# Gathers of the lower expert rows moved ahead of the last store, eight gather buffers and two latent bank pairs in a conformer, attention and MoE decoder trunk

## What was changed

- The higher row is now that of the higher-numbered expert (`hot_hi`, by `expert_no`), the lower row that of the other. The lower gathers of all eight tiles go out when all stores but the last block's have landed (`lo_stored`), into eight buffers of their own; the higher ones after the last (`all_stored`). VectorE adds the lower rows ahead of `combine`, which now adds the higher rows alone.
- After layer 1 all eight higher gathers are issued together into eight buffers, and `fin` has eight buffers, laid over those of the lower rows. After layer 0 four are issued together and the others one per tile.
- The first four residual tiles are loaded back when the gate and up weights are split, the others after them.
- `w_dkv` lies elsewhere and is loaded before the last store has landed; `w_dq` is folded during the last block's down product; `shift_2` is made ahead of the gathers.
- M of even tiles uses banks 2 and 3, of odd tiles 6 and 7, and waits for the latents of two tiles back; the query part comes first.
- Each routing pass has three more VectorE operations (`numbered`, `hot`), each plan one more, and the weights two fewer.

```diff
--- before.py
+++ after.py
@@ -116,6 +116,9 @@
     return 2 + (PART_NO[part] - 1) % 4 if part in FIRST_PARTS else PART_BANK[part[0], part[2]]
...
+LATENT_BANKS = ((2, 3), (6, 7))
@@ -265,11 +268,14 @@
         masks_sum = at("masks_sum", 37136, EARLY + 1, NE)
+        expert_no = at("expert_no", 37136 + NE * (EARLY + 1), NE)
         early = at("early", 38144, 4, NE)
         tab = at("tab", 38208, N_TAB, dt=I32)
-        got = [at(f"got{n}", 21504 + D * n, D)[:] for n in range(3)] + [rt[:, 0:8, :].rearrange("p a b -> p (a b)")]
-        fin = [at(f"fin{n}", 8192 + D * n, D) for n in range(2)]
-        got_last = [at(f"got_last{n}", 11264 + D * n, D)[:] for n in range(8)]
+        got_hi = [[at(f"got_hi0{n}", 21504 + D * n, D)[:] for n in range(3)] + [rt[:, 0:8, :].rearrange("p a b -> p (a b)")],
+                  [at(f"got_hi1{n}", 20480 + D * n, D)[:] for n in range(NT)]]
+        got_lo = [[at(f"got_lo0{n}", (15360 + D * n if n < 5 else 28672 + D * (n - 5)), D)[:] for n in range(NT)],
+                  [at(f"got_lo1{n}", 11264 + D * n, D)[:] for n in range(NT)]]
+        fin = [at(f"fin{n}", 11264 + D * n, D) for n in range(NT)]
         final_row = at("final_row", 10240, D)
@@ -278,7 +284,7 @@
         xnT = [[at(f"xnT{u}{n}", 24576 + 2048 * u + 1024 * n, KD, P, dt=F32R) for n in range(2)] for u in range(2)]
-        w_dkv = at("w_dkv", 28672, KD, KVR + ROPE)
+        w_dkv = at("w_dkv", 0, KD, KVR + ROPE)
         w_dq = at("w_dq", 34816, KD, QR)
...
@@ -522,10 +529,19 @@
                     sp.dma_start(w_dq[:], a["w_dq"][0].rearrange("(k p) n -> p k n", p=P)).then_inc(aw_in[1], 16)
-                for n in range(3):
-                    sp.wait_ge(m.lo[n], (m.n_down + PIECES if n == 2 else m.n_split) + PIECES * NE)
-                for i in range(NT):
-                    sp.dma_start(xr[:, i, :], x_res[m.l][i * P:(i + 1) * P, :]).then_inc(x_back, 16)
+                for n in range(2):
+                    sp.wait_ge(m.lo[n], m.n_split + PIECES * NE)
+                for i in range(4):
+                    load_residual(m, i)
+                if m.l == 0:
+                    sp.wait_ge(m.lo[2], m.n_down + PIECES + PIECES * NE)
+                    sp.dma_start(w_dkv[:], a["w_dkv"].rearrange("(k p) n -> p k n", p=P)).then_inc(aw_in[0], 16)
+                sp.wait_ge(x_back, 16 * (NT * m.l + 4))
+                for i in range(4, NT):
+                    load_residual(m, i)
+            def load_residual(m, i):
+                sp.dma_start(xr[:, i, :], x_res[m.l][i * P:(i + 1) * P, :]).then_inc(x_back, 16)
@@ -535,8 +551,7 @@
-            sp.wait_ge(m.all_out, m.turn)
-            sp.dma_start(w_dkv[:], a["w_dkv"].rearrange("(k p) n -> p k n", p=P)).then_inc(aw_in[0], 16)
+            sp.wait_ge(m.all_out, m.all_stored)
             uq = a["w_uq"][0].rearrange("(k p) (h n) -> p k h n", p=P, h=NH)
@@ -578,14 +593,13 @@
             load_experts(m)
-            sp.wait_ge(m.all_out, m.turn)
+            sp.wait_ge(m.all_out, m.lo_stored)
             sp.dma_start(final_row[:], a["final_g"].partition_broadcast(P)).then_inc(misc_in, 16)
...
                 sp.wait_ge(f_ok, i + 1)
-                sp.dma_start(dst[i], fin[i % 2][:]).then_inc(out_done[i % 2], 16)
-            for u in range(2):
-                sp.wait_ge(out_done[u], 16 * NT // 2)
+                sp.dma_start(dst[i], fin[i][:]).then_inc(out_done, 16)
+            sp.wait_ge(out_done, 16 * NT)
@@ -644,23 +658,33 @@
-            def gather(m, i):
+            def gather(m, i, high):
+                d = (d_lo, d_hi)[high][:, i:i + 1] if m.l else route_back[:, i, 2 + high:3 + high].bitcast(I32)
+                if high and i < 4:
+                    pool.wait_ge(rows_got[i], 48 * m.l + 16)
+                elif high and m.l == 0:
+                    pool.wait_ge(m.x, m.n_x + i - 3)
+                landed = rows_got_late if high and i >= 4 and m.l else rows_got[i % 4] if high or i < 4 else rows_got_lo
+                pool.indirect_dma_start(m.got_hi[i % len(m.got_hi)] if high else m.got_lo[i], None, sorted_rows,
+                                        bass.IndirectOffsetOnAxis(ap=d, axis=0)).then_inc(landed, 16)
+            def first_gathers(m):
+                pool.wait_ge(m.all_out, m.lo_stored)
                 if m.l == 0:
                     pool.wait_ge(mine_in, 32)
-                for n in range(2):
-                    d = (d_lo, d_hi)[n][:, i:i + 1] if m.l else route_back[:, i, 2 + n:3 + n].bitcast(I32)
-                    buf = 2 * (i % m.depth) + n
-                    if i >= m.depth:
-                        pool.wait_ge(m.x, m.n_x + i - m.depth + 1)
-                    pool.indirect_dma_start(m.bufs[buf], None, sorted_rows, bass.IndirectOffsetOnAxis(ap=d, axis=0)
-                                            ).then_inc(rows_got[i % 4 if m.l else buf], 16)
+                for i in range(NT):
+                    gather(m, i, False)
+                pool.wait_ge(m.all_out, m.all_stored)
+                for i in range(len(m.got_hi)):
+                    gather(m, i, True)
...
             roots_and_scatter(layers[0])
-            pool.wait_ge(layers[0].all_out, 1)
+            first_gathers(layers[0])
@@ -668,21 +692,17 @@
-            for i in range(NT + 3):
+            for i in range(NT + 2):
                 if i < NT:
-                    gather(layers[0], i)
-                if 1 <= i <= NT:
-                    last_roots(2 * NT, i - 1)
-                if i >= 3:
-                    q_roots(i - 3)
+                    last_roots(2 * NT, i)
+                if i + 4 < NT:
+                    gather(layers[0], i + 4, True)
+                if i >= 2:
+                    q_roots(i - 2)
             roots_and_scatter(layers[1])
-            pool.wait_ge(layers[1].all_out, 2)
-            for i in range(4):
-                gather(layers[1], i)
+            first_gathers(layers[1])
             for i in range(NT):
                 last_roots(4 * NT, i)
-                if i + 4 < NT:
-                    gather(layers[1], i + 4)
@@ -925,21 +945,34 @@
                 store(total)
+                act_e.wait_ge(m.rows_in, 16 * total + 32)
+                act_e.wait_ge(m.rowsT_l, total + 1)
+                act_e.wait_ge(m.y_out, 16 * total + 16)
+                nc.scalar.activation(sm[:, 40:41], sm[:, 40:41], ACT.Copy).then_inc(m.all_out, 1)
+                if m.l == 0:
+                    act_e.wait_ge(aw_in[1], 16)
+                    act_e.wait_ge(mod_ok, 3)
+                    for k in range(KD):
+                        fold(0, k)
                 store(total + 1)
+                if m.l == 0:
+                    act_e.wait_ge(aw_in[0], 16)
+                    for k in range(KD):
+                        fold(1, k)
                 act_e.wait_ge(m.y_out, 16 * total + 32)
-                act_e.wait_ge(m.rows_in, 16 * total + 32)
+                act_e.wait_ge(m.all_out, m.lo_stored)
                 nc.scalar.activation(sm[:, 40:41], sm[:, 40:41], ACT.Copy).then_inc(m.all_out, 1)
-
-            def last_squares(m, i):
-                act_e.wait_ge(m.x, m.n_x + i + 1)
-                squares(i)
-
-            moe(layers[0])
...
                 nc.scalar.activation(w_d[0][:, k, cols_at], src, ACT.Copy, scale=gain).then_inc(split_h, 1)
+            def last_squares(m, i):
+                act_e.wait_ge(m.x, m.n_x + i + 1)
+                squares(i)
+            moe(layers[0])
...
@@ -1002,13 +1036,6 @@
-            act_e.wait_ge(aw_in[1], 16)
-            act_e.wait_ge(mod_ok, 3)
-            for k in range(KD):
-                fold(0, k)
-            act_e.wait_ge(aw_in[0], 16)
-            for k in range(KD):
-                fold(1, k)
             act_e.wait_ge(part_ps, 1)
...
@@ -1324,6 +1351,10 @@
                 ch(V.tensor_tensor(sM_all[:, c], s, mask, ALU.mult))
+                numbered, hot = rt[:, 6, 0:nt * NE], hot_hi[:, c]
+                ch(V.tensor_tensor(by_expert(numbered), by_expert(mask), each_tile(expert_no[:], nt), ALU.mult))
+                ch(V.tensor_reduce(one(0), by_expert(numbered), AX_X, ALU.max))
+                ch(V.tensor_tensor(by_expert(hot), by_expert(numbered), one(0).unsqueeze(2).to_broadcast([P, nt, NE]), ALU.is_equal))
                 dve.wait_ge(m.mask, m.mask_late if t0 else m.mask_early)
@@ -1342,7 +1373,9 @@
                 ch(V.tensor_tensor(pos_all[:, c], pos_all[:, c], mask_all[:, c], ALU.mult))
-                ch(V.tensor_reduce(pos_hi[:, t], by_expert(pos_all[:, c]), AX_X, ALU.max))
+                work = rt[:, 6, 0:(t1 - t0) * NE]
+                ch(V.tensor_tensor(work, pos_all[:, c], hot_hi[:, c], ALU.mult))
+                ch(V.tensor_reduce(pos_hi[:, t], by_expert(work), AX_X, ALU.add))
                 ch(V.tensor_reduce(pos_lo[:, t], by_expert(pos_all[:, c]), AX_X, ALU.add))
...
@@ -1534,28 +1566,55 @@
                 hidT()
+                if l == 0:
+                    for k in range(KD):
+                        fold_low(0, k)
```

(129 more changed lines are left out.)

## What the kernel has to compute

```python
def shared_kv(x, kv_in_g, w_dkv, kv_norm_g, w_ukv, cos, sin):
    ckv = rms_norm(x, kv_in_g) @ w_dkv                    # 1024 x (256 + 64)
    latent = rms_norm(ckv[..., :KV_LORA_RANK], kv_norm_g)
    k_rope = apply_rope(ckv[..., KV_LORA_RANK:], cos, sin)
    ...

def moe_ffn(h, router_w, router_b, w_gate, w_up, w_down):
    idx, w = route(h2, router_w, router_b)                # TOP_K = 2
    order = jnp.argsort(flat_e)                           # rows sorted by expert, in blocks of 128
    ...
    def expert_block(args):
        xr, e = args
        return (jax.nn.silu(xr @ w_gate[e]) * (xr @ w_up[e])) @ w_down[e]
    yb = lax.map(expert_block, (xb, blk_e)).reshape(n_rows, D)
    y = jnp.zeros((T + 1, D), h.dtype).at[buf_tok].add(yb * buf_w[:, None])[:T]

def reference(...):
    for l in range(DEPTH):                                # DEPTH = 2
        h = modulate(x, norm1_g[l], sh1, sc1)
        if l < N_A:
            mix = conformer_conv(h, ...)
        else:
            k_nope, k_rope, v = shared_kv(x, kv_in_g, w_dkv, kv_norm_g, w_ukv, cos, sin)
            cq = rms_norm(h @ w_dq[j], q_norm_g[j])       # 1024 x 384
            ...
            mix = mla_attention(q_nope, q_rope, k_nope, k_rope, v) @ w_o[j]
        x = x + g1[:, None, :] * mix
        h = modulate(x, norm2_g[l], sh2, sc2)
        x = x + g2[:, None, :] * moe_ffn(h, ...)
    return rms_norm(x, final_g)
```

## Baseline

| | |
|---|---|
| time, median of 3 | 2197.68 us (2193.51 to 2200.54) |
| the profiled execution's own time | 2199.82 us |
| its span | 2198.1 us |
| mean granted TensorE clock | 0.938 |
| TensorE busy | 1920.2 us (87%) |
| VectorE busy | 1381.0 us (63%) |
| ScalarE busy | 909.8 us (41%) |
| GpSimd busy | 123.3 us (6%) |

### Its profile

How to read it: one execution, slowest core, us unless ns; L and a number is a source line. 1 busy time by engine, 2 the same in 40 slices (tenths; PEclk the granted TensorE clock), 3 DMA queues, 4 the chain that set the end, 5 groups by cost and what they waited for, 6 DMA issues and landing times. The chain is left out here.

```text
span 2198.1 us, 26900 instructions
## 1 busy us (share of the span) xinstructions
PE 1920.2 (87%) x9153; PEld 1506.3 (69%) x9154; DVE 1381.0 (63%) x2048; ACT 909.8 (41%) x1337; POOL 123.3 (6%) x180
## 2 busy tenths in 40 slices
PE   2999998799499999996677899998994999999980
PEld 2677798455388888884666677776552888888870
DVE  4787697235766877765444656564347576758775
ACT  4421022222356766653222444443112465657651
POOL 0000010002100000000310000000003000000005
PEclk9999999899699999998788899999996999999995
DMA  6687684023667877777310000004216676759877
GB/s 222 218 291 270 249 278 176 21 61 126 239 243 294 341 292 286 292 286 262 134 58 22 7 12 17 7 7 161 78 50 259 255 286 235 301 218 370 308 265 279
DMA packets 165901, 427.28 MB, mean 194 GB/s; under 512 B 15740, under 2 KB 33409, under 8 KB 165761
## 3 DMA queue, kind: packets, MB, share of 16 engines
q1 hardware_dynamic: 137116, 319.81, 40.1%
q10 hardware_dynamic: 15274, 54.63, 6.6%
q0 software_dynamic: 13440, 51.91, 6.5%
HBM read 347.10 MB, written 79.22 MB: 194 GB/s over the span
## 5 line engine op out<-in xcount | busy, mean ns | idle before, releaser
L1425 DVE TENSOR_TENSOR w_l<-raw,w_h 128x1024 fp32r<-128x1024 f32 x392 | 453.6, 1219 | 31.1 <-ACT w_h L845 29.5
L845 ACT ACTIVATE w_h<-raw 128x1024 fp32r<-128x1024 f32 x392 | 382.9, 1048 | 154.8 <-PE ps L1750 85.5
L1750 PE MATMUL ps<-w_h,rowsT_h 128*128 128x512 f32 x768 | 306.1, 399 | 4.7 <-DVE rowsT_l L1482 4.7
L1750 PE MATMUL ps<-w_h,rowsT_l 128*128 128x512 f32 x768 | 301.5, 393 | 0.0
L1750 PE MATMUL ps<-w_l,rowsT_h 128*128 128x512 f32 x768 | 300.8, 392 | 0.0
L1750 PE MATMUL ps<-w_h,hidT_h 128*128 128x512 f32 x400 | 161.7, 404 | 12.2 <-DVE hidT_l L1486 12.2
L1750 PE MATMUL ps<-ring,hT_h 128*128 128x512 f32 x512 | 163.7, 401 | 7.2 <-DVE hT_l L1136 7.1
L1750 PEld LDWEIGHTS ps<-w_h,rowsT_h 128*128 128x128 f32 x768 | 145.4, 189 | 34.4 <-DVE rowsT_l L1482 5.5
L1750 PEld LDWEIGHTS ps<-w_h,rowsT_l 128*128 128x128 f32 x768 | 145.2, 189 | 31.5
L1750 PEld LDWEIGHTS ps<-w_l,rowsT_h 128*128 128x128 f32 x768 | 145.5, 189 | 29.2
L1750 PE MATMUL ps<-w_h,hidT_l 128*128 128x512 f32 x400 | 157.5, 394 | 0.0
(11 more groups left out here) (331 smaller groups left out, 3014.0 us busy)
## 6 DMA issues: line engine op xcount, KB each, us to landing
raw<-in_exp_w_gate SPq DMA_DIRECT2D x64, 1024.0 KB, 8.3
raw<-in_exp_w_up SPq DMA_DIRECT2D x64, 1024.0 KB, 7.6
raw<-in_exp_w_down SPq DMA_DIRECT2D x64, 1024.0 KB, 9.6
ada_t<-in_ada_wT SPq DMA_DIRECT2D x96, 512.0 KB, 5.3
rows<-sorted_rows ACTq DMA_DIRECT2D x52, 512.0 KB, 6.1
sorted_rows<-y_sb ACTq DMA_DIRECT2D x52, 512.0 KB, 6.7
sorted_rows<-rt POOLq DMA_DIRECT2D x8, 2240.0 KB, 9.7
xr<-in_x SPq DMA_DIRECT2D x16, 512.0 KB, 10.5
```

The costliest lines, as they stand in the source:

```text
L845: nc.scalar.activation(part_h[n][:, c, :], raw[n][:, c, :], ACT.Copy).then_inc(m.hi[n], 1)
L1425: V.tensor_tensor(part_l[n][:, c, :], raw[n][:, c, :], part_h[n][:, c, :].bitcast(F32), ALU.subtract).then_inc(m.lo[n], 1)
L1750: return nc.tensor.matmul(dst, w, x, start=first, stop=last)
```

## On the chip

The edit saved 2.4% of the run time.

| | before | after |
|---|---|---|
| time, median | 2198.28 us (2193.51 to 2200.54) | 2144.77 us (2144.52 to 2147.24) |
| ratio, 95% interval | | 0.9762 [0.9744, 0.9780] |
| span of the profiled execution | 2198.1 us | 2145.5 us |
| mean granted TensorE clock | 0.938 | 0.949 |

What follows compares the result with a forecast made beforehand. The prediction saw TensorE not dense in two places, between the layers (TensorE setting the latent stage's pace once waits go) and after the last expert. Terms 27 + 9 + 11 - 2 = 45 us gave 2153 us, range 2142 to 2170.

Steps and rivals of the forecast that it cites:

- Latent stage: Between the layers: a second bank pair lets M run on during TensorE's 27.5 us of waits for `cqn`; 27 us gain.
- The strongest rival: Denser middle lowers the clock in the attention behind; early gathers delay both layers' ends; 2205 us, chance of slower 0.01.
- Ahead of the stage: Before M(0): folds and lower rows done early, M(0) 17 to 18 us after landing, landing 1.5 us later; 9 us gain.
- End of the kernel: Outputs after the last expert: two VectorE operations per tile, seven steps about 18 instead of 28.8 us; 11 us gain.
- Routing: Extra routing operations on short tiles in both layers, on the path into the experts; about 2 us loss.

## Looking back

### Why the prediction of 2153 us held, which term was wrong, and where luck helped

The forecast was faster, 45 us of gain, 2142 to 2170 us; measured were 2144.77 us and 53.5 us of gain. The main cause is the second PSUM bank pair in the latent stage between the layers, where each tile's 48 matmuls with the folded weights (M) no longer wait for the latents of the tile ahead: with the pair alone added to the kernel before, the time was 2161.9 us (34.3 us less), and with it alone taken out of the changed kernel 2191.7 us (46.9 us more). The pair is worth more in the changed kernel: 8.5 of the 12.6 us between the two figures lie in this stage (84.9 us long with the pair alone, 76.4 in the changed kernel), where VectorE no longer waits for two gathers per tile. The kernel before itself took 2198.28 and 2196.24 us in the two sets of runs, and the second figure compares across them, so it may be off by some 2 us.

That the sum came so near owes something to luck. Between the two profiled executions the gain is 52.6 us. The term of the latent stage was 17.8 us too small (27 against 44.8), and three others together 12.1 us too hopeful: 9 us ahead of the stage against 4.2, 11 at the end against 8.1, a loss of 2 up to the last output of layer 0 against 6.4. With the latent term right and the others as forecast, the sum would have been 63 us and the forecast 2135 us, below its own range.

**Latent stage, forecast 27 us, measured 44.8: the step that failed.** The forecast took the 27.5 us of TensorE's recorded waits as all that could be saved, and priced the matmuls at the 93.0 us that they had been busy. That they were waits for the single bank pair was right: with one pair put back into the changed kernel, they came to 27.6 us again, and the stage to 121.3 us. But they also lowered the clock of what stood behind them. The granted clock of the kernel before over one tile, the wait with the transposes, then the two halves of M:

```profile
1099.80:1105.10 5.30, 1.63 (x15) 1.39 (x13) 2.53 (x9) 4.36 (x13) 3.33 (x7) 0.99 0.15 27
1105.10:1110.30 5.20, 5.14 (x24) 5.01 (x24) 3.95 (x9) 0.00 (x0) 0.48 (x1) 0.68 0.49 174
1110.30:1115.10 4.80, 4.80 (x28) 4.56 (x27) 1.82 (x3) 0.00 (x0) 0.00 (x0) 1.00 0.27 109
```

TensorE stands still for most of the first stretch; in the second, with matmuls back to back, the clock is 0.68 (partly at the lower of its two levels, 1.2 GHz), and in the third 1.00 (2.4 GHz). Each of the seven waits has such a slow first half behind it (24 matmuls of 320 columns in 5.2 to 6.5 us, against 3.76 us at the full clock with two pairs). It was shown by filling the wait: with one bank pair, twenty useless matmuls in front of each wait brought M from 9.35 to 10.70 us down to 7.97 us or less, the clock of the stage from 0.81 to 0.99, the stage from 121.3 to 103.1 us, and the kernel from 2191.7 to 2173.0 us, 18.6 us for work that computes nothing. So the term should have read 27 for the waits and 17 to 18 for the clock. The 0.82 stood in the very row of the latent stage from which the forecast took its 93.0 us; multiplied, 93.0 x 0.82 is 76 us at the full clock, an estimate from that row alone, and the changed kernel took 76.4. The same product is 76.0 us with one pair put back (93.8 x 0.81), 75.4 with the pair alone (80.2 x 0.94) and 74.9 in the changed kernel (77.2 x 0.97), so it is good to 1 or 2 us here; the changed kernel's own 0.97 comes from its first tile, where M took 9.75 us at a clock of 0.80. The Trainium skill, "TensorE: Matmul & The Clock Gate", section "HAM oscillation — how this bites in real kernels", describes a loop whose wait makes each following tile start at the half rate; the filled wait agrees with that.

**The strongest rival: one half didn't come, the other came small.** It feared that a denser stage would lower the clock in the attention behind, and that the early gathers would delay the last stores. Over 420 us of attention the kernel before was granted 0.98, the changed one over 416 us 0.99:

```profile
1238.00:1658.00 420.00, 406.25 (x1831) 279.48 (x1832) 220.81 (x470) 145.62 (x290) 9.79 (x19) 0.98 0.15 52
1196.00:1612.00 416.00, 401.12 (x1828) 277.15 (x1829) 222.43 (x476) 145.36 (x290) 8.61 (x18) 0.99 0.15 51
```

The whole stretch from the last M to the last output of layer 1 went from 964.3 to 962.3 us. The stores were delayed, by 3.7 us after layer 0 and 2.6 us after layer 1, which is far from eating the gain.

**Ahead of the stage, forecast 9 us, measured 4.2.** The forecast had M begin 17 to 18 us after the last store's landing instead of 28, and the landing 1.5 us later. M comes 20 us after the landing (8.8 us to the first addition of a higher row, 11.3 from there), and the landing itself moved by 3.7 us: from output to signal 5.9 us before, 9.6 us after. The Trainium skill, "DMA: Bandwidth & Descriptors", section "Queues, rings and completion order", has each engine take turns among the queues that hold work for it; with the lower gathers held back until the store had landed, the signal came within 6.1 us again, as that rule would have it.

**End of the kernel, forecast 11 us, measured 8.1.** With the lower rows added beforehand, outputs follow each other every 2.79 us in the mean ((2139.54 - 2120.00) / 7; six steps of 2.92 and a last one of 2.00), not 2.6, and the seven steps take 19.5 us instead of the forecast 18 and the 28.8 before. The first output comes 12.0 us after the last store's landing instead of 13.7. The landing took 7.6 us from its issue instead of 5.0, and the forecast had no term for that here, though it had one for layer 0. What stretches the steps is the root on GpSimd. Lines of one step of the changed kernel, and its last root:

```profile
2124.13 1.28 DVE L1599 SCALAR_TENSOR_TENSOR xr<-got_hi,w_hi,xr 128x1024 f32<-128x1024 f32 x1
2124.34 1.47 POOL L624 TENSOR_TENSOR rstd<-rstd,neghalf 128x1 f32<-128x1 f32 x1
...
2125.85 1.28 DVE L1790 SCALAR_TENSOR_TENSOR fin<-xr,rstd,final_row 128x1024 f32<-128x1024 f32 x1 [0.44 <-POOL rstd L624]
...
2138.96 0.55 POOL L624 TENSOR_TENSOR rstd<-rstd,neghalf 128x1 f32<-128x1 f32 x1
```

The root of one column takes 0.55 us when VectorE is idle, and 1.47 us when it begins while VectorE adds a gathered row: it ends 0.4 us after VectorE does, and the output waits 0.44 us for it. No run separates the eight output and gather buffers from the lower rows added beforehand, so how the 8.1 us divide between them is open. The Trainium skill, "SBUF — State Buffer", section "SBUF: two separate sides", says that a VectorE operation with two SBUF inputs holds a port pair against a GpSimd operation that reads SBUF; the 1.47 us agree.

**Routing, forecast 2 us of loss, its true size open.** The stretch up to layer 0's last output grew by 6.4 us between the two profiled executions. Two executions of code with the old routing had layer 0's first expert output at 601.9 and 603.3 us, four with the new one at 605.8 to 608.5, on average 4.7 us later. Some 0.8 us of it lie between two tiles at the early masks (18.5 us with the old routing, 19.3 to 19.4 with the new), up to 1.3 us behind the last tile; behind the last tile of layer 1 it is 0.9 to 1.0 us. The rest falls in the output projection of the convolution, where executions of the same code already differ by 1.5 us; no run took the routing operations out alone, so what they cost there is open.

**Early lower rows.** With the lower gathers sent out only after the last store, the kernel took 14.2 us more (2158.97 against 2144.77). In the profiled executions, whose spans differ by 9.9 us, the end of the kernel is 7.5 us longer (54.6 against 47.1) and the stretch ahead of the first M 5.6 us (35.4 against 29.8); the other stretches together are 3.2 us shorter.

### What to carry to other kernels

A wait in front of matmuls can cost twice, by its length and by the clock of the matmuls behind it; here 27 us and 17 to 18 us. Read the granted clock of the stage before pricing, and take busy time times clock as an estimate of what the matmuls need once nothing waits: here 76 us instead of 93. When a transfer on the critical path is given company that was moved ahead to overlap it, count the slower landing too, at every place where it occurs; a full DMA share (1.00) around the transfer shows it.

### What the runs showed of the hardware that was not expected

- Matmuls whose results nobody reads, put into the seven waits of the latent stage, made a kernel 18.6 us faster (2191.67 to 2173.04 us): the stage took 103.1 us at a granted clock of 0.99 instead of 121.3 us at 0.81.
- Behind a wait of 3.7 us between transposes and M, M ran at a granted clock of 0.68 in its first half in the kernel before. In the same kernel with two bank pairs, 24 matmuls that came after a wait of 2.0 us and eight transposes took 5.29 us, against 3.76 us with no wait.
- A 512 KB store took 2.7 us from issue to signal with the DMA engines idle until its issue (DMA share 0.47 over it), and 7.6 us beside gathers issued ahead of it (DMA share 1.00).
- A one-column root on GpSimd took 1.47 us beside a VectorE addition of two SBUF operands, and 0.55 us without.
